# The mix of heads row by row between the last steps of a recurrence, and products that nobody reads

**Profile.** One profiled execution on the slowest core, in us unless ns is written; L12 is line 12 of the kernel. 1 busy time (PEld: TensorE's weight loads), 2 busy tenths in 40 slices (PEclk: granted clock), 3 DMA queues, 4 the chain that ended last, 5 costly groups with the idle time before them and its releaser, 6 DMA issues. The chain is left out here.

```text
span 674.9 us, 13760 instructions; the slowest of 8 cores (666.2 to 674.9 us)
## 1 busy us (share of the span) xinstructions
PE 596.9 (88%) x5818; PEld 460.0 (68%) x5818; DVE 440.0 (65%) x786; ACT 285.7 (42%) x425; POOL 112.0 (17%) x89
## 2 busy tenths in 40 slices
PE   6779898999799989997699799999977679999995
PEld 2257765777577778997477677777764347888864
DVE  3892667898979893995334353454512369989874
ACT  3443336444444422101244334444322067777773
POOL 0392213316141512110101010111000000000000
PEclk9699898999799999999689799999968689999999
DMA  8619602044624489150902422211064079999920
GB/s 226 186 46 154 176 1 93 1 134 100 192 44 133 97 212 292 32 127 6 294 35 58 133 65 66 65 27 42 23 240 146 1 265 307 347 345 336 343 88 32
DMA packets 54573, 92.98 MB, mean 138 GB/s; under 512 B 17072, under 2 KB 37584, under 8 KB 49136
## 3 DMA queue, kind: packets, MB, share of 16 engines
q1 hardware_dynamic: 54512, 92.10, 46.0%
HBM read 80.03 MB, written 12.06 MB: 136 GB/s over the span
## 5 line engine op out<-in xcount | busy, mean ns | idle before, releaser
L138 PE MATMUL acc<-h_hi,w_hi 128*128 128x512 f32 x224 | 92.4, 412 | 7.6 <-POOL h_lo L567 3.7
L139 PE MATMUL acc<-h_hi,w_lo 128*128 128x512 f32 x224 | 88.9, 397 | 0.0
L140 PE MATMUL acc<-h_lo,w_hi 128*128 128x512 f32 x224 | 88.8, 397 | 0.0
L563 POOL TENSOR_TENSOR w_lo<-w_raw,w_hi 128x1024 fp32r<-128x1024 f32 x18 | 48.3, 2685 | 161.4 <-ACT w_hi L395 161.4
L138 PEld LDWEIGHTS acc<-h_hi,w_hi 128*128 128x128 f32 x224 | 43.2, 193 | 29.1 <-issue 14.1
L140 PEld LDWEIGHTS acc<-h_lo,w_hi 128*128 128x128 f32 x224 | 43.0, 192 | 9.5
L139 PEld LDWEIGHTS acc<-h_hi,w_lo 128*128 128x128 f32 x224 | 43.3, 193 | 8.2
L1778 DVE TENSOR_TENSOR w_lo<-w_units,w_hi 128x2048 fp32r<-128x2048 f32 x20 | 45.7, 2291 | 3.8 <-ACT w_hi L1661 3.3
L1661 ACT ACTIVATE w_hi<-w_units 128x2048 fp32r<-128x2048 f32 x20 | 38.2, 1912 | 7.9 <-PE ps_side_then_acc L140 3.2
L1778 DVE TENSOR_TENSOR w_lo<-x_then_keys_and_values,w_hi 128x2048 fp32r<-128x2048 f32 x17 | 38.9, 2291 | 3.4 <-ACT w_hi L1661 2.9
L1471 POOL TENSOR_TENSOR state<-state_before_decay,chunk_decays 128x128 f32<-128x128 f32 x32 | 12.9, 403 | 167.8 <-DVE state_before_decay L1529 167.8
(11 more groups left out here) (306 smaller groups left out, 1452.3 us busy)
## 6 DMA issues: line engine op xcount, KB each, us to landing
w_units<-w_units SPq DMA_DIRECT2D x24, 1024.0 KB, 12.1
x_then_keys_and_values<-w_units SPq DMA_DIRECT2D x17, 1024.0 KB, 12.3
w_raw<-w_in SPq DMA_DIRECT2D x31, 512.0 KB, 4.7
rwkv_factors<-bias_then_factors SPq DMA_DIRECT2D x16, 512.0 KB, 7.9
work_then_factors<-rwkv_factors SPq DMA_DIRECT2D x32, 256.0 KB, 4.9
x_then_keys_and_values<-xT SPq DMA_DIRECT2D x16, 256.0 KB, 9.2
bias_skewed<-bias_then_factors SPq DMA_DIRECT2D x8, 192.0 KB, 14.6
inverted_blocks<-bias_then_factors SPq DMA_DIRECT2D x16, 64.0 KB, 2.5
```

The costliest lines, as they stand in the source:

```text
L138: pe.matmul(out, a_hi, b_hi, start=first, stop=False)
L139: pe.matmul(out, a_lo, b_hi, start=False, stop=False)
L140: return pe.matmul(out, a_hi, b_lo, start=False, stop=last)
L563: pool.tensor_tensor(w_lo[:, f % RING, :], w_raw[:, j % RAW, :], w_hi[:, f % RING, :].bitcast(F32), ALU.subtract).then_inc(w_split, 1)
```

**Old kernel.**

- device time, median of three executions: 676.29 us
- the lowest of them: 674.99 us
- the profiled execution: 676.61 us
- span of its slowest core: 674.9 us
- TensorE busy: 596.9 us (88%)
- VectorE busy: 440.0 us (65%)
- ScalarE busy: 285.7 us (42%)
- GpSimd busy: 112.0 us (17%)

**Task.**

```python
h = rms_norm(x, norm_mix_pre[i])
z = h @ w_in[i]
y_rwkv = rwkv7_time_mix(z_rwkv, ...)     # 8 heads of 64: a recurrence over time, group norm, gate
y_dsa = dsa_attention(z_dsa, ...)        # 8 heads of 64: attention over the 256 best keys
mix = jnp.concatenate([y_rwkv, y_dsa], axis=-1).astype(x.dtype) @ w_out[i]
x = x + rms_norm(mix, norm_mix_post[i])
h = rms_norm(x, norm_ffn_pre[i])
f = jnp.square(jax.nn.relu(h @ w_ffn1[i])) @ w_ffn2[i]
x = x + rms_norm(f, norm_ffn_post[i])
gate = jax.nn.sigmoid(rms_norm(x, norm_ple_pre[i]) @ w_ple_gate[i])
x = x + rms_norm((p[i] @ w_ple[i]) * gate, norm_ple_post[i])
```

**Change tried.** Units 0 and 1 are issued one row a slot: unit 0 in slots 86 to 89, unit 1 in slots 90 to 93. In slot 93, after `y_gated[0]`, rows 0 and 1 of unit 3 follow those of unit 2. In each of the slots 94 to 100 TensorE multiplies two blocks of `tail.y` by the identity, 128x256, into a bank of the levels which nobody reads any more. The wait for `out_copied` moves ahead of those for `level_added`, in the same slot.

```diff
                 if n == TURN_AT + 1:
+                    pe.wait_ge(out_copied, 1)
                     for h in range(2):
                         pe.wait_ge(level_added[h], LV * (TILES - 1) + 1)
-                if n in (TURN_AT + 1, TURN_AT + 2):
-
-                    pe.wait_ge(out_copied, 1)
-                    mix(n - TURN_AT - 1, range(UNIT_K))
+                if 0 <= n - TURN_AT - 1 < NH * UNIT_K:
+                    u, row = divmod(n - TURN_AT - 1, UNIT_K)
+                    mix(u, range(row, row + 1))
                 if (0, OWN_TILE + 1, 9) in both:
 
                     pe.wait_ge(y_gated[0], 1)
-                    mix(NH, range(0, 2))
-            mix(NH + 1, range(0, 2))
+                    for u in range(NH, RAW_UNITS):
+                        mix(u, range(0, 2))
+                if n > TURN_AT + NH * UNIT_K:
+
+                    pe.matmul(tail.levels[:, 4, :], ident, tail.y[:, PAIRS:PAIRS + 2, :], start=True, stop=True)
```

**Predicted.** Bound: in-order TensorE, where mix rows delay ready steps of two recurrences. 4.7 + 0.65 - 0.3 + 1.65 + 0.6 = 7.3 us (669.3 us); with one clock fall 5.4 us, 671.2, or 671.0 us by the median; range 668.0 to 674.5 us.

**After the run.** New time over old: 0.9924, so faster.

The changed kernel takes 670.73 us (median of 7 executions, 667.83 to 677.83) where the kernel before takes 676.29 us: a ratio of 0.9924 with a 95% interval of 0.9898 to 0.9949, which is 3.4 to 6.9 us. A second set of executions of the same change gave 0.9906 (0.987 to 0.9942). The prediction was 671.0 us.

A forecast was written before the change was run, and what follows sets the result against it.

The forecast's parts named there:

- The spreading: Slots 86 to 93: one row a slot brings half 1's first L1208 from 518.15 to 513.4 us, 4.7 us gained.
- the row of 0.86 us: Mix on TensorE: a row is two records of 0.43 us at full clock; row 2 costs 0.6 us before L1223.
- The half that was called hidden: L1223 to half 1's first L1208: row 3 and unit 1's row 0 fit TensorE's 1.98 us idle time, costing nothing.
- turn_y of half 0: L1185 and L1186, 1.54 us at half clock before, run at full clock: 0.65 us gained.
- The block of slot 93: Half 1's second L1208 to L1223: five rows instead of two, 4.6 us at full clock against 4.29 us, 0.3 us lost.
- The unread products, turn_y of half 1 and the last rows: After half 1's L1223, at full clock: 1.0 us gained behind turn_y, 0.65 us in turn_y, 0.6 us in the last rows.
- The loads: Unit 0's and 1's reloads go out some 3 and 7 us later; nothing waits, put at 0.
- One fall of the two: Clock falls in one of two idle times, ahead of slot 93 or half 1's turn_y: 5.4 us gained, chance 0.47.
- Rival 1: The clock holds through both idle times, ahead of slot 93 and of half 1's turn_y: 669.3 us, chance 0.18.
- rival 2: The clock falls in both idle times, ahead of slot 93 and half 1's turn_y: 3.5 us gained, 673.1 us, chance 0.19.
- Rival 3: Spread rows let the clock fall near 508 us until slot 93: 1.8 us late, 678.4 us, chance 0.06.
- rival 4: Code lands behind unit 1's load, now at slot 93; TensorE's wait shrinks the gain by up to 3.24 us, chance 0.05.

The follow-up runs named there:

- e4: The change plus four more unread 128x256 products in slot 92, in the idle time ahead of slot 93: 674.75 us, ratio 0.9933 to the kernel before.
- e3: The change with units 0 and 1 in blocks of four rows again, the rest kept: 675.22 us, ratio 1.0014 to the kernel before.
- e1: The change with units 0 and 1 spread, but unit 3's first rows back behind the last slot and no unread products: 671.02 us, ratio 0.9949.
- e2: The change without its unread products: 672.76 us, ratio 0.9975 to the kernel before.
- e5: The change with SP's four early 1 MB loads moved later, two behind the attention's output, two behind unit 1's reload: 666.65 us, ratio 0.9819.
- e6: The change with mix rows ahead of the last four placed where TensorE would idle, two unread products remaining: 664.08 us, ratio 0.9789.
- c1: The change once more with no edit, on another chip: 671.43 us, ratio 0.9906 to the kernel before.
- e7: The change with both mix rows placed in TensorE's idle times and SP's loads moved later: 659.03 us, ratio 0.9715 to the kernel before.

**Why the prediction came out, step by step.**

The time was right (671.0 us against 670.73 us) and the mechanism was the one it named, but not each step had its size.

- **The spreading** (4.7 us) gave 4.05 us on core 4. The step that was mis-sized is the row of 0.86 us. That figure came from a block of rows; a row alone between narrow steps delays the next step by 1.05 us (495.35 to 496.40 us, 498.85 to 499.90 us). With L1208's own products, 0.40 us where I counted 0.25 us, and L1177, wholly exposed at 0.61 us where I counted 0.5 us, L1223 came 2.06 us after L1208 and not 1.65 us. The half that was called hidden was hidden: ScalarE's copy came 2.88 us after L1223 (2.87 us predicted), and the two rows in between cost 0.07 us.
- **turn_y of half 0** (0.65 us) gave 0.66 us: L1185 and L1186 took 0.88 us (505.69 to 506.57 us), not 1.54 us. The rest of the 0.92 us is a term that the sum left out: L1227 ahead of them took 0.38 us to the start of L1185 and not 0.63 us, at the full clock too.
- **The block of slot 93** takes 4.88 us at the full clock (e4), not 4.6 us. What the fall costs, 1.7 us, was right: 6.58 us on core 4.
- **The unread products, turn_y of half 1 and the last rows** (2.25 us) gave 2.05 us, and e3 gave 2.04 us for them without the spreading. On core 4 slot 93 took all of it back (2.29 us), by unit 3's two rows and the fall. So what the change does beyond the spreading gained nothing on balance there. e1, with a lower mean d, and e3, with a ratio of 1.0014, agree: the gain is the spreading's.
- **The loads**, put at 0, moved nothing: 131.9 us from the next stage to the end.
- **One fall of the two** was right in number for core 4, but it was no matter of chance: the fall was ahead of slot 93 on six of the eight cores and ahead of half 1's `turn_y` on none. The unread products held the clock there, as e2 shows without them. Rival 1 is what cores 1 and 6 did, rival 2 what no core did. Rival 3 fell: among the spread rows the clock stayed at 1.00 where it was 1.00 at the first, and rose to it on the other four cores. Of rival 4 there was no sign behind slot 93.
- **What was not foreseen** is the class that begins the mix at 0.50. I took the profiled core's 1.00 at 505.6 us for all cores. Of the change's cores the four slowest don't have it, which costs them 1.55 us (34.3 against 32.75 us). The trace of before had it too, on cores that I didn't read for this: the first block of eight records takes 5.3 to 5.7 us on cores 0, 5, 6 and 7, where core 2 takes 3.67 us.

So the median agrees better than its parts, and that it came within 0.3 us is in part luck: on the slowest cores d gave 3.1 us, and 2.7 us came from an earlier first row, which the prediction held fixed. d fell by 4.5 us in the mean over the cores, where 5.4 us was forecast. The other 1.1 us of the 5.6 us between the medians lie within the interval of the ratio (3.4 to 6.9 us); in the profiles the stage also starts earlier, in code that the change doesn't touch. Why that start differs so much over cores (494 to 506 us in these two executions), beyond the stop, and which cores then begin at 0.50, stays open.

The prediction also took the stop of the earlier trace rows for a danger only to the new loads. It was a loss of the kernel before, on all its cores, and taking it away (e5) gave about as much again as the change.

**What to carry to other kernels.**

Independent products belong where a chain of short steps makes the engine wait anyway: list its waits, put one piece into each with the price of a piece that stands alone, and leave the places without a wait empty (e6: 5.7 us less for this stage than with one row in each slot, both at the full clock). A product that nobody reads pays where an idle time is followed by work that runs slower for it, but useful work in the same place is better. And a stop without a releaser is to be looked for on every core, with what the DMA queues were doing then, because the slowest core sets the time.

**What the runs showed of the hardware.**

- A float32 product 128x512 costs 0.86 us from start to start in a block of them at 2.4 GHz, and 1.05 us where products of 64 columns follow it.
- An idle time of 2.19 us ahead of slot 93 was followed by 0.50 on six of eight cores in the change, and on six in c1; the same idle time had no fall behind it on the other two. One of 1.85 us behind three unread products had none on any core. Filled to 0.46 us, the first had none either (e4).
- The clock could stay low through work almost without a gap: on core 0 of the change it is 0.50 as far as the first row at 502.4 us, with TensorE busy for 9.08 of the 9.20 us ahead of it, in narrow products. On core 7 it was up again only among the rows of the mix, on core 4 already at 493.8 us, ahead of them.

```profile
492.80:502.00 9.20, 9.08 (x99) 7.97 (x99) 0.75 (x3) 1.59 (x5) 0.40 (x1) 0.50 0.45 159
```

- With two 1 MB loads of SP in flight TensorE stopped for up to 3.24 us, though none of their data is what it reads next; with the loads issued some steps later, it stopped on none of the eight cores (e5, e7).
